# Residual rows of tiles 9 to 15: when they are made, and where they wait

**Profiler page.** How to read it: one execution, slowest core, us unless ns; L and a number is a source line. 1 busy time by engine, 2 the same in 40 slices (tenths; PEclk the granted TensorE clock), 3 DMA queues, 4 the chain that set the end, 5 groups by cost and what they waited for, 6 DMA issues and landing times.

```text
span 1435.8 us, 18991 instructions; the slowest of 8 cores (1422.0 to 1435.8 us)
## 1 busy us (share of the span) xinstructions
PE 1273.9 (89%) x7608; PEld 611.8 (43%) x7608; DVE 779.0 (54%) x1275; ACT 530.8 (37%) x930; POOL 264.4 (18%) x244
## 2 busy tenths in 40 slices
PE   0898999988677689899999996698999999999996
PEld 0444555443334244444444442244444444444442
DVE  2861111256667683444333334999636465474698
ACT  0444777665656653552222221244131201203100
POOL 0007250023233341024443332000000000000000
PEclk9999999999888889999999998999999999999998
DMA  9511004001010042472234205201532131130122
GB/s 201 157 65 41 14 26 61 1 15 23 8 23 8 15 89 59 67 162 33 33 41 58 35 30 140 51 30 30 89 53 36 30 59 30 30 55 5 44 88 103
DMA packets 41064, 76.75 MB, mean 53 GB/s; under 512 B 2448, under 2 KB 25360, under 8 KB 39952
## 3 DMA queue, kind: packets, MB, share of 16 engines
q0 software_dynamic: 30480, 39.85, 18.6%
q1 hardware_dynamic: 10496, 35.69, 7.4%
HBM read 106.99 MB, written 8.39 MB: 80 GB/s over the span
## 4 chain that ended last, share of the span: by engine, by line
PE 66%; DVE 19%; ACT 6%; DMA 4%; issue 4%; POOL 1%; SPq 0%; DVEq 0%; POOLq 0%; ACTq 0%
PE pp L1026 14%; PE pp L987 12%; PE pp L1037 10%; PE pp L992 6%; PE pp L810 4%; DVE big L1296 4%; PE pp L733 3%; DMA big<-x 3%; ACT big L1047 3%; DVE big L1487 3%; PE pp L702 3%; PE pp L730 2%; PE pp L706 2%; PE pp L745 2%; PE pp L807 2%
## 5 line engine op out<-in xcount | busy, mean ns | idle before, releaser
L1047 ACT ACTIVATE big<-pp 128x512 f32<-128x512 f32 (+4 forms) x610 | 387.2, 652 | 661.2 <-PE pp L1026 266.5
L1296 DVE TENSOR_TENSOR big<-pp,big 128x512 f32<-128x512 f32 (+2 forms) x496 | 321.1, 656 | 352.9 <-PE pp L992 153.1
L1026 PE MATMUL pp<-big 128*128 128x512 bf16 x1024 | 227.3, 383 | 0.0
L1037 PE MATMUL pp<-big 128*128 128x512 bf16 x1024 | 222.9, 380 | 0.0
L987 PE MATMUL pp<-big 128*128 128x512 bf16 x768 | 181.4, 379 | 1.2 <-ACT big L1047 1.2
L1037 PEld LDWEIGHTS pp<-big 128*128 128x128 bf16 x1024 | 100.4, 98 | 121.6 <-issue 1.3
L1026 PEld LDWEIGHTS pp<-big 128*128 128x128 bf16 x1024 | 100.5, 99 | 119.8 <-issue 3.3
L810 PE MATMUL pp<-big 128*128 128x512 bf16 x512 | 128.2, 401 | 7.2 <-ACT big L1047 7.2
L987 PEld LDWEIGHTS pp<-big 128*128 128x128 bf16 x768 | 75.1, 98 | 91.7 <-issue 1.3
L992 PE MATMUL pp<-big 128*128 128x512 bf16 x384 | 98.6, 379 | 0.0
L620 POOL TENSOR_TENSOR big<-big 128x512 bf16<-128x512 f32 (+1 forms) x64 | 79.0, 1255 | 58.0 <-DVE big L1391 57.9
(11 more groups left out here) (104 smaller groups left out, 1222.6 us busy)
## 6 DMA issues: line engine op xcount, KB each, us to landing
big<-x SPq DMA_DIRECT2D x32, 512.0 KB, 13.7
big<-w_ff POOLq DMA_DIRECT2D x16, 1024.0 KB, 8.3
y<-big SPq DMA_DIRECT2D x16, 512.0 KB, 2.6
big<-w_mg POOLq DMA_DIRECT2D x8, 768.0 KB, 9.3
big<-lnp SPq DMA_DIRECT2D x8, 512.0 KB, 6.4
big<-w_hgs POOLq DMA_DIRECT2D x16, 256.0 KB, 5.6
big<-nab SPq DMA_DIRECT2D x8, 448.0 KB, 3.5
big<-w_na POOLq DMA_DIRECT2D x3, 1024.0 KB, 16.8
```

The costliest lines, as they stand in the source:

```text
L1026: pe.go(e.matmul(out=bk, lhsT=w1[g % 2][:, kc, fb * 128:(fb + 1) * 128], rhs=x1T[:, kc, tb * 512:(tb + 1) * 512], start=(kc == 0), stop=(k ...
L1037: pe.go(e.matmul(out=bk, lhsT=hT[g_ % 3][:, fb, i * 128:(i + 1) * 128], rhs=w2[g_ % 3][:, fb, hf * 512:(hf + 1) * 512], start=(g_ == g and ...
L1047: act.go(e.activation(out=out, in_=in_, func=func, scale=scale), s)
L1296: dve.go(e.tensor_tensor(out=out, in0=in0, in1=in1, op=op), s)
```

**Starting point.**

| what | before |
|---|---|
| median of 3 runs (lowest to highest) | 1437.54 us (1435.78 to 1438.41) |
| the profiled execution, and its span on the slowest core | 1437.03 us, 1435.8 us |
| span of the eight cores | 1422.0 to 1435.8 us |
| TensorE busy, share of the span | 1273.9 us, 89% |
| VectorE busy, share of the span | 779.0 us, 54% |
| TensorE busy, 835 to 880, 880 to 925 and 925 to 970 us | 43.05, 21.86, 40.82 of 45 us |
| VectorE busy in the same stretches | 18.33, 35.28, 43.98 of 45 us |
| granted clock of TensorE at 880 to 888, 888 to 896, 896 to 904 and 904 to 912 us | 0.75, 0.50, 0.89, 0.79 |
| w_out matmuls of one tile, the 16 of 900.19 and of 908.28 us | 3.63, 5.13 us |
| transposes of one tile | 0.62 us |

**Reference program.**

```python
x = layer_norm(x, ln_emb_g, ln_emb_b)
proj = x @ w_in[l]                       # branch columns and three gates
...
merged = g_na * (y_na @ w_branch_na[l]) + g_hg * (y_hg @ w_branch_hg[l]) + g_mem * (y_mem @ w_branch_mem[l])
x = layer_norm(ALPHA * x + merged @ w_out[l], ln1_g[l], ln1_b[l])
h = jnp.square(jax.nn.relu(x @ w_ff1[l]))
x = layer_norm(ALPHA * x + h @ w_ff2[l], ln2_g[l], ln2_b[l])
```

**Patch.** Nine loads of x become interleaved: tiles 0 to 5 are loaded to their own buffers as before; tiles 9 to 15 go one after another through buffer x1[6] during the gates, each loaded, made into its residual and stored to that tile's rows of the output y; tiles 6, 7 and 8 follow in their own buffers. After the gates, tiles 9 to 15 are loaded into their own buffers from y instead of from x, behind the load of g1 and b1 as before, and the output stage uses them as they are. The residuals of the sixteen tiles now all stand between blocks of the gates, in the order 9, 0, 10, 1, ..., 15, 6, 7, 8, after blocks 1, 3, ..., 27, 30 and 31. The final result overwrites the same rows of y.

```diff
--- before.py
+++ after.py
@@ -358,6 +358,7 @@
         p_gate, p_br, a_gate, v_m, g_m = (sem(n) for n in ("p_gate", "p_br", "a_gate", "v_m", "g_m"))
 
         d_x1, a_gs, v_rg, v_r3 = [sem(f"d_x1_{i}") for i in range(NT)], sem("a_gs"), sem("v_rg"), sem("v_r3")
+        d_rs = sem("d_rs")
         d_wo, d_g1, p_o3, v_o3 = sem("d_wo"), sem("d_g1"), sem("p_o3"), sem("v_o3")
         v_st1, v_ag1, a_sq1, v_rc1, v_g1 = (sem(n) for n in ("v_st1", "v_ag1", "a_sq1", "v_rc1", "v_g1"))
         v_x1, a_x1b, p_tr1, a_x1T = (sem(n) for n in ("v_x1", "a_x1b", "p_tr1", "a_x1T"))
@@ -459,11 +460,11 @@
         def Q(ap, qr):
             return ap[:, qr * 512:(qr + 1) * 512]
 
-        def resid_at(n):
-
-            if n in (30, 31):
-                return n - 23
-            return n // 4 if n % 4 == 2 and n < 28 else None
+
+
+        resid_order = [x for k in range(7) for x in (9 + k, k)] + [7, 8]
+        resid_pos = {k: p for p, k in enumerate(resid_order)}
+        resid_at = {2 * p + 1 if p < 14 else 16 + p: k for p, k in enumerate(resid_order)}
 
 
 
@@ -530,16 +531,25 @@
 
             sp.wait_ge(p_ms, 32)
             sp.wait_ge(v_y3, 16)
-            for i in range(NT):
-                if i >= 9:
-                    sp.wait_ge(p_br, 96)
-                    sp.wait_ge(g_m, 64)
-                elif i >= 7:
+            for i in range(6):
+                sp.dma(x1[i], x_d[i * 128:(i + 1) * 128, :], d_x1[i])
+            for i in range(9, NT):
+                sp.wait_ge(d_rs, 16 * (i - 9))
+                sp.dma(x1[6], x_d[i * 128:(i + 1) * 128, :], d_x1[i])
+                sp.wait_ge(v_r3, resid_pos[i] + 1)
+                sp.dma(y_d[i * 128:(i + 1) * 128, :], x1[6], d_rs)
+            for i in range(6, 9):
+                if i == 6:
+                    sp.wait_ge(d_rs, 16 * 7)
+                else:
                     sp.wait_ge(p_br, 84)
-                if i == 9:
-                    sp.dma(g1, lnp_d[2:3, :].to_broadcast([128, D]), d_g1)
-                    sp.dma(b1, lnp_d[3:4, :].to_broadcast([128, D]), d_g1)
                 sp.dma(x1[i], x_d[i * 128:(i + 1) * 128, :], d_x1[i])
+            sp.wait_ge(p_br, 96)
+            sp.wait_ge(g_m, 64)
+            sp.dma(g1, lnp_d[2:3, :].to_broadcast([128, D]), d_g1)
+            sp.dma(b1, lnp_d[3:4, :].to_broadcast([128, D]), d_g1)
+            for i in range(9, NT):
+                sp.dma(x1[i], y_d[i * 128:(i + 1) * 128, :], d_x1[i])
             sp.wait_ge(v_r3, 16)
             sp.dma(g2, lnp_d[4:5, :].to_broadcast([128, D]), d_g2)
             sp.dma(b2, lnp_d[5:6, :].to_broadcast([128, D]), d_g2)
@@ -1472,12 +1482,13 @@
 
             def resid(k):
 
+                buf = x1[k] if k < 9 else x1[6]
                 dve.wait_ge(a_gs, 2)
                 dve.wait_ge(d_x1[k], 16)
-                dve.go(e.scalar_tensor_tensor(out=x1[k], in0=x1[k], scalar=lnst[:, k, 0:1], in1=gbuf, op0=ALU.subtract,
+                dve.go(e.scalar_tensor_tensor(out=buf, in0=buf, scalar=lnst[:, k, 0:1], in1=gbuf, op0=ALU.subtract,
                                               op1=ALU.mult), v_rg)
-                dve.wait_ge(v_rg, k + 1)
-                dve.go(e.scalar_tensor_tensor(out=x1[k], in0=x1[k], scalar=lnst[:, k, 3:4], in1=bbuf, op0=ALU.mult,
+                dve.wait_ge(v_rg, resid_pos[k] + 1)
+                dve.go(e.scalar_tensor_tensor(out=buf, in0=buf, scalar=lnst[:, k, 3:4], in1=bbuf, op0=ALU.mult,
                                               op1=ALU.add), v_r3)
 
             def ln_apply(i, g, b, s_ag, s_sq, s_rc, s_g, s_out):
@@ -1504,8 +1515,8 @@
                 else:
                     dve.wait_ge(g_m, 2 * q + 1)
                 tt(macc[q % 2] if b == 0 else tmpm[q % 2], bank((2 * n + 1) % 8), sg[n % 2], ALU.mult, v_m)
-                if b == 2 and resid_at(q) is not None:
-                    resid(resid_at(q))
+                if b == 2 and q in resid_at:
+                    resid(resid_at[q])
 
 
             def square(x):
@@ -1528,10 +1539,12 @@
                     dve.wait_ge(v_y, n - 32)
                     tt(xa, bk, xa, ALU.add, v_y)
 
-            resid(9)
             for i in range(NT + 2):
                 if i < NT:
-                    dve.wait_ge(v_r3, i + 1)
+                    if i < 9:
+                        dve.wait_ge(v_r3, resid_pos[i] + 1)
+                    else:
+                        dve.wait_ge(d_x1[i], 32)
                     for hf in range(2):
                         x = ("o", i, hf)
                         xa = x1[i][:, hf * 512:(hf + 1) * 512]
@@ -1543,8 +1556,6 @@
                     ln_apply(i, g1, b1, v_ag1, a_sq1, v_rc1, v_g1, v_x1)
                 if i >= 6:
                     square(("f", 0, (i - 6) % 4, (i - 6) // 4))
-                if i + 10 < NT:
-                    resid(i + 10)
                 if i >= NT:
                     for k in range(2):
                         for hf in range(2):
```

**After the run.** The kernel now needs 1.8% less time.

The changed kernel takes 1410.15 us (median; 1409.17 to 1412.62) against 1437.54, 27.4 us less by the medians: a ratio of 0.982 with a 95% interval of 0.9803 to 0.9836, or 23.6 to 28.3 us less. The profiled execution took 1409.88 us, its slowest core spans 1408.7 us, and the eight cores span 1398.6 to 1408.7 us. VectorE is busy 784.5 us (779.0 before), TensorE 1264.3 us (1273.9).

The account below looks back on a forecast made before the run. VectorE was taken to set the output stage's pace. The wait (8.9 us) and the residuals (15.1 us) sum to 24.0 us, less 1 to 2 us for TensorE's clock: 1415 us predicted, range 1409 to 1424.

Parts of the forecast that it names:

- The residuals, 6 x 2.51 = 15.1 us: Output stage: tiles 0 to 5 lose 2.51 us of VectorE each, 15.1 us; nothing changes from tile 6 on.
- The wait, 8.9 us: Output stage, tile 0: applying waits only for g1 and b1, by about 885.4 us instead of 894.34: 8.9 us.
- The gates, no cost.: Gates: seven more residuals cost VectorE some 2.5 us each and fit, as it is busy 17.00 of 45 us.
- The trip through the shared buffer, no stall.: Gates: each tile has about 31 us against a 2.6 us store and 3.7 us load; tightest tile 6, no stall.
- TensorE's clock, 1 to 2 us taken off.: Output stage: at clock 0.50 TensorE needs about twice its time a tile; 1 to 2 us off the gain.
- The way to end slower that was named: Gates: shared-buffer store and load outlast their blocks, TensorE stops 4 us per tile, 28 us: about 1441.5 us; chance 0.03.
- The sum itself: Output stage: the gains from the wait and the residuals together, 24.0 us, all on the chain.

**Why the prediction was right.**

Forecast were 1415 us (1409 to 1424), and 1410.15 were measured, near the fast end of the range. The change made the kernel faster because VectorE, which sets the pace of the output stage, lost the work of seven residuals and a wait there: in the mean of the eight cores 15.1 us for six of the residuals, and 8.7 us for the wait with the seventh, that of tile 9, in it. With six of the seven residuals moved to the gates and the wait kept, the time fell by 14.8 us (1435.01 to 1420.20); with all seven left out altogether it fell by 23.3 us, to 1411.73, no further than with the change.

- *The residuals, 6 x 2.51 = 15.1 us* for six tiles that each had one behind them, read from the gap between two operations of VectorE in a stage where it never pauses. From tile 0 to tile 15 the stage took 102.63 us before and 87.55 after, 15.08 less, on each of the eight cores within 0.05 us. This was right because VectorE runs on without a wait between these tiles before and after (busy 43.98 and 43.99 of 45 us from 925 us on): the period from tile to tile went from 8.0 to 5.48 us, and for the tiles that also square a feed-forward block it stayed at 6.08 us.

- *The wait, 8.9 us*, from the load of g1 and b1 (scale and shift of the layer norm) taking over from the load of tile 9 as the last thing that tile 0 waits for. The mechanism was right: VectorE now waits 5.97 us for that load and for no tile. The term measured 8.74 us in the mean of the eight cores (20.40 to 11.66 us after the last product of the gates), and so close a fit is in part luck: the forecast was read from the slowest core, and there it was 10.36 us (23.18 to 12.82), because g1 and b1 landed 9.3 us after their issue and not the 10.8 of before. Removing the wait alone, with the residuals made one tile later, brought only 4.7 us (1435.01 to 1430.29): tile 9's own residual is inside the 8.7 us, and it must leave the stage too before the rest is gained.

- *The gates, no cost.* The added residuals cost VectorE more than the 2.5 us allowed for each, 3.4 us (637.97 to 641.38 for the first): they overlap GpSimd's additions, and the second operation takes 2.17 us there instead of the 1.28 us of the output stage. The Trainium skill's page "SBUF — State Buffer", under "Who interferes with whom", says that a VectorE instruction with two SBUF inputs contends with a GpSimd instruction that reads SBUF, for a pair of ports that is an exclusive lock, and that the order of issue decides who blocks. The trace agrees: GpSimd's addition, 1.26 us alone, starts at 638.20 us inside VectorE's first residual operation (637.97 to 639.25) and takes 2.17 us, and VectorE's second one, from 639.28, then takes 2.17 us as well. Each loses 0.9 us, a little less than what was left of the other's operation (1.05 and 1.09 us). None of it reached TensorE: the gates took 249.97 us before and 249.55 after.

- *The trip through the shared buffer, no stall.* The tightest tile, 6, had its load issued at 830.72 us and landed 4.5 us later, and VectorE took it up at 839.99 us, right behind the product ahead of it: 4.8 us to spare. The way to end slower that was named, 4 us of stall in the gates for each of the seven tiles, is not in the trace: TensorE is busy 245.00 of 245 us from 625 to 870 us.

- *TensorE's clock, 1 to 2 us taken off.* This step failed. It assumed that a low clock in the first tiles would make TensorE slower than VectorE's new period. In the run that kept the wait, the granted clock did fall to 0.52 for 8 us, and the period was 5.48 us from the first tile on. The four result banks let TensorE run two tiles ahead of VectorE, and its trace shows what that was worth: tile 2's matmuls, slowed from 3.62 to 5.52 us, still ended 4.7 us before VectorE took them up. Nothing was to be taken off.

The sum itself was 24.0 us, and the two stretches that the change moved give 23.8 in the mean of the cores and 25.5 on the slowest, which the metric follows. The interval of the measured gain, 23.6 to 28.3 us, holds the sum at its lower end. So the 4.9 us between forecast and result are 1.5 us taken off for the clock, 1.5 us by which the wait was sized too small on the slowest core, and about 1.6 us in stretches that the change does not touch (0.7 ahead of the gates, 0.9 behind the output of tile 15), with the medians 0.3 us further apart than the spans. Of the 26.0 us by which the mean span of the eight cores fell (1429.12 to 1403.12), 2.35 us lie ahead of the gates, where both kernels do the same; the kernel with the seven residuals left out, which runs the same program as the one before up to the end of the gates, was 1.98 us shorter there as well, so no run shows that the change has a part in them.

**What to carry to other kernels.**

Where an engine runs through a stage without a break, as VectorE did here, work that can be done in an earlier stage in which that engine idles is worth its full duration (15.1 us for six residuals of 2.51), even if its result must go out to HBM and back; the transfers cost nothing here, where each tile had some 31 us (four of the 32 blocks of the gates) for a few us of DMA. An operation placed at the head of a stage in program order makes everything behind it wait for its input, so look there first for a load that is issued only when the stage before gives its buffers back. And ask what takes over as the last wait: taking out the wait for tile 9 alone brought 4.7 us, because the load of g1 and b1, and tile 9's own work, stood right behind it.

**What the runs showed of the hardware.**

Not expected: the cost of VectorE and GpSimd meeting in the gates, although the median of the second residual operation was 2.17 us in the kernel before already (1.28 us at least, in the output stage). All sixteen took 2.17 us in the changed kernel, and GpSimd's second addition rose from 1523 to 1717 ns in the mean of 32. The line of the costliest groups for it (busy time, mean ns), of the kernel before:

```profile
L654 POOL TENSOR_TENSOR big<-big 128x512 bf16<-128x512 f32 x32 | 48.7, 1523 | 46.6 <-DVE big L1296 46.6
```

and of the kernel after:

```profile
L664 POOL TENSOR_TENSOR big<-big 128x512 bf16<-128x512 f32 x32 | 55.0, 1717 | 46.6 <-DVE big L1306 46.6
```

The 6.3 us that GpSimd lost are seven times 0.9 us (2.17 less 1.26), one for each added residual.

TensorE's clock cost less than was feared. With the residuals one tile later TensorE was busy for 1.27 of 8 us while VectorE stood for g1 and b1, and with the wait kept for 0.21 of 7 us; the granted clock of the 8 us that followed was 0.51 and 0.52, close to the lower level (0.50, 1.2 GHz), and 1.00 in the 8 us after those. Neither shows in VectorE's period, 8.0 us with a residual in it and 5.48 without.
